# Part of the final RMSNorm's scaling moved from VectorE to GpSimd in a decoder layer with a mixture of experts

**Trace summary.** How to read it: one execution, slowest core, us unless ns; L and a number is a source line. 1 busy time by engine, 2 the same in 40 slices (tenths; PEclk the granted TensorE clock), 3 DMA queues, 4 the chain that set the end, 5 groups by cost and what they waited for, 6 DMA issues and landing times.

```text
span 1274.6 us, 21688 instructions
## 1 busy us (share of the span) xinstructions
PE 1061.8 (83%) x8152; PEld 619.0 (49%) x8153; DVE 488.8 (38%) x852; ACT 285.0 (22%) x355; POOL 43.2 (3%) x72
## 2 busy tenths in 40 slices
PE   9999999999998777767778888767667788876775
PEld 8999987878886332322323333222223233332232
DVE  5546799875535222222222222222222222222233
ACT  5333455255512111111111111111111111111112
POOL 1201030020000000000000000000000000000000
PEclk9999999999998888877889999887978789998798
DMA  8546633535678999999999999999999999999986
GB/s 330 175 165 205 199 134 132 198 133 205 257 289 372 398 427 428 429 430 428 428 428 429 428 428 428 428 429 428 430 429 429 428 428 428 429 428 428 414 372 253
DMA packets 59503, 448.81 MB, mean 352 GB/s; under 512 B 4110, under 2 KB 4240, under 8 KB 35792
## 3 DMA queue, kind: packets, MB, share of 16 engines
q1 hardware_dynamic: 58464, 446.71, 85.0%
q0 software_dynamic: 720, 0.60, 0.5%
q10 hardware_dynamic: 288, 1.06, 0.2%
HBM read 446.25 MB, written 2.10 MB: 352 GB/s over the span
## 4 chain that ended last, share of the span: by engine, by line
PE 47%; DMA 41%; DVE 6%; issue 3%; ACT 2%; SPq 1%; DVEq 0%; ACTq 0%
DMA wbuf<-in_ffn_w_down 39%; PE bank L1745 9%; PE bank L1783 9%; PE bank L1416 8%; PE bank L1537 6%; PE bank L1498 4%; PE bank L1795 2%; PE bank L1727 2%; PE bank L1470 2%; DVE w_split L935 2%; PE bank L1447 1%; DVE arena L953 1%; SPq L463 1%; PE bank L1736 1%; DMA wbuf<-in_w_out 1%
## 5 line engine op out<-in xcount | busy, mean ns | idle before, releaser
L1359 DVE TENSOR_TENSOR y<-bank,y 128x512 f32<-128x512 f32 x240 | 146.2, 680 | 265.5 <-PE bank L1795 265.5
L1783 PE MATMUL bank<-wbuf,arena 128*32 128x512 f32 (+1 forms) x960 | 171.7, 783 | 82.8 <-DMA wbuf<-in_ffn_w_down 82.8
L1745 PE MATMUL bank<-wbuf,arena 128*32 128x256 f32 (+1 forms) x1792 | 137.3, 438 | 31.7 <-issue 31.6
L935 DVE TENSOR_TENSOR w_split<-wbuf,w_split 128x4096 fp32r<-128x4096 f32 x29 | 128.4, 4428 | 78.1 <-ACT w_split L691 78.1
L1291 DVE TENSOR_TENSOR arena<-bank,arena 128x128 f32<-128x128 f32 (+1 forms) x30 | 9.4, 314 | 351.4 <-ACT arena L840 351.4
L691 ACT ACTIVATE w_split<-wbuf 128x4096 fp32r<-128x4096 f32 x29 | 105.2, 3627 | 144.5 <-DMA wbuf<-in_w_in 117.3
L1783 PEld LDWEIGHTS bank<-wbuf,arena 128*32 128x32 f32 (+1 forms) x960 | 37.1, 133 | 188.4 <-DMA wbuf<-in_ffn_w_down 116.8
L1745 PEld LDWEIGHTS bank<-wbuf,arena 128*32 128x32 f32 (+1 forms) x1792 | 70.8, 123 | 102.3 <-issue 76.1
L1795 PE MATMUL bank<-arena 32*128 32x512 f32 (+1 forms) x480 | 96.2, 644 | 26.6 <-ACT arena L845 26.6
L1745 PE MATMUL bank<-hT,arena 128*32 128x256 f32 (+1 forms) x432 | 83.1, 498 | 33.1 <-issue 33.1
L835 ACT ACTIVATE arena<-bank 128x256 f32<-128x256 f32 (+1 forms) x30 | 12.6, 419 | 406.2 <-PE bank L1745 406.2
(11 more groups left out here) (348 smaller groups left out, 1136.9 us busy)
## 6 DMA issues: line engine op xcount, KB each, us to landing
wbuf<-in_ffn_w_down SPq DMA_DIRECT2D x60, 2048.0 KB, 21.8
wbuf<-in_ffn_w_gate SPq DMA_DIRECT2D x30, 2048.0 KB, 19.0
wbuf<-in_ffn_w_up SPq DMA_DIRECT2D x30, 2048.0 KB, 23.4
wbuf<-in_w_in SPq DMA_DIRECT2D x21, 2048.0 KB, 7.5
gate_second<-in_ffn_w_gate SPq DMA_DIRECT2D x15, 2048.0 KB, 24.3
hT<-in_ffn_w_gate SPq DMA_DIRECT2D x15, 2048.0 KB, 18.9
arena<-in_ffn_w_up SPq DMA_DIRECT2D x15, 2048.0 KB, 23.4
up_second<-in_ffn_w_up SPq DMA_DIRECT2D x15, 2048.0 KB, 28.8
```

The lines of the kernel that those rows point to most:

```text
L935: V.tensor_tensor(w_split[:, j % 3, 0, :], wbuf[:, j % 3, 0, :], w_split[:, j % 3, 1, :].bitcast(F32), ALU.subtract).then_inc(w_lo_made, 1)
L1359: V.tensor_tensor(cols, bank[SCATTER_BANK[s]][:, :], cols, ALU.add).then_inc(y_added, 1)
L1745: ins = mm(bank[4][S * j:S * (j + 1), 0:width], xTe[:, kk * S:(kk + 1) * S], weights[j // (J // 2)][:, a:a + width], start=(kk == 0), stop ...
L1783: ins = mm(bank[6 + g][S * j:S * (j + 1), :], hTe[:, q * S:(q + 1) * S], wbuf[:, 2, q // 2, a:a + COLS], start=(q == 0), stop=(q == QF - 1 ...
```

**Starting point.**

| what | value |
|---|---|
| time of the kernel, median | 1276.96 us |
| the profiled execution's own time | 1276.38 us |
| its span in the trace | 1274.6 us |
| last of VectorE's adds into `y` ends | 1264.74 us |
| first tile's sum of squares is there | 1264.39 us |
| second tile's last partial sum is there | 1266.97 us |
| VectorE's 1024-column piece of the first tile's second half | 1267.08 to 1268.35 us |
| GpSimd busy in the whole kernel | 43.2 us (3%) |
| stores of the result | 5, of 512, 512, 512, 256 and 256 KB |

**Reference program.**

```python
def rmsnorm(x, g):
    xf = x.astype(jnp.float32)
    y = xf * lax.rsqrt(jnp.mean(xf * xf, axis=-1, keepdims=True) + EPS)
    return (y * g.astype(jnp.float32)).astype(x.dtype)
...
        x = x + hier_moe(rmsnorm(x, norm2_g[l]), router_group_w[l], ...)
    return rmsnorm(x, final_norm_g)
```

**Patch.** The second half of tile 0 and the last quarter of tile 1 are scaled by GpSimd, in two operations in place: a multiply by the norm weight as soon as the sums of squares have read the columns, and a multiply by the reciprocal once VectorE has made it. VectorE keeps the first half of tile 0 and the first three quarters of tile 1, and signals each reciprocal. SyncE waits for two counters, with the stores in the same order as before.

```diff
-            stores = [(0, slice(0, D // 2)), (0, slice(D // 2, D))] + [(1, cols) for cols in OUT_COLS]
-            for n, (t, cols) in enumerate(stores):
-                sp.wait_ge(out_made, n + 1)
+            stores = [(0, slice(0, D // 2), out_made, 1), (0, slice(D // 2, D), out_made_pool, 1),
+                      (1, OUT_COLS[0], out_made, 2), (1, OUT_COLS[1], out_made, 3), (1, OUT_COLS[2], out_made_pool, 2)]
+            for t, cols, made, needed in stores:
+                sp.wait_ge(made, needed)
                 sp.dma_start(out_v[:, t, cols], y[:, t, cols]).then_inc(out_stored, 16)
...
+            pool.wait_ge(final_g_in, 16)
+            for t, cols in ((0, slice(D // 2, D)), (1, OUT_COLS[2])):
+                pool.wait_ge(sumsq3, 4 if t else 1)
+                step(nc.gpsimd.tensor_tensor(y[:, t, cols], y[:, t, cols], final_g[:, cols], ALU.mult))
+                pool.wait_ge(r3_made, t + 1)
+                nc.gpsimd.tensor_scalar(y[:, t, cols], y[:, t, cols], r3[:, t:t + 1], None,
+                                        ALU.mult).then_inc(out_made_pool, 1)
...
             dve.wait_ge(root3, 1)
-            link(V.reciprocal(r3[:, 0:1], rt3[:, 0:1]))
+            V.reciprocal(r3[:, 0:1], rt3[:, 0:1]).then_inc(r3_made, 1)
+            dve.wait_ge(r3_made, 1)
             finish(0, slice(0, D // 2))
             dve.wait_ge(sumsq3, 4)
             V.tensor_reduce(ss3[:, 4:5], ss3[:, 1:4], AX_X, ALU.add).then_inc(summed3, 1)
-            finish(0, slice(D // 2, D))
             dve.wait_ge(root3, 2)
-            link(V.reciprocal(r3[:, 1:2], rt3[:, 1:2]))
-            for cols in OUT_COLS:
+            V.reciprocal(r3[:, 1:2], rt3[:, 1:2]).then_inc(r3_made, 1)
+            dve.wait_ge(r3_made, 2)
+            for cols in OUT_COLS[0:2]:
                 finish(1, cols)
```

More of the change, by code:

```diff
@@ L365, in hybrid_layer @@
         root3 = sem("root3")
+        r3_made = sem("r3_made")
         out_made = sem("out_made")
+        out_made_pool = sem("out_made_pool")
         out_stored = sem("out_stored")
```

**Predicted.** The bound was the tail's scaling pieces, VectorE and GpSimd taking turns: 3.2 + 5.35 = 8.6 us, last piece near 1272.9 instead of 1271.08, stores following. So 1276.96 + 1.8 = 1278.8 us, range 1276.6 to 1280.4.

**Outcome.** New time over old: 1.0019, so close to no change.

The changed kernel took 1278.74 us (median of 22 runs, 1276.47 to 1282.18) against 1276.61 us for the kernel before (22 runs beside them, 1274.23 to 1281.43): ratio 1.0019, 95% interval 1.0010 to 1.0027, so 2.1 us slower by the medians.

The account below looks back on a forecast made before the run.

Parts of the forecast that it names:

- GpSimd starts at once when the sum of squares is there and holds VectorE's first piece back: At the tail, GpSimd's first multiply begins at about 1264.45 us and delays VectorE's first scaling piece to 1266.85.
- scaling costs GpSimd what a copy of as many columns costs: GpSimd's one-input passes at the tail: 1.06 us for 1024 columns, about 0.6 for 512, within 5.35 us of GpSimd work.
- all of VectorE's remaining 3.2 us add to GpSimd's: At the tail the engines take turns: VectorE's 3.2 us and GpSimd's 5.35 add up to 8.6, last piece near 1272.9.
- The prediction's strongest rival: Tail pieces overlap after all, GpSimd's second tile piece ends near 1270.6 us, and the kernel takes 1276.5; no separate chance given.
- the stores had gaps and follow the last piece: Output stores at the tail have slack, so the last store lands 3.5 us after the last scaling piece.
- The prediction's sum: Tail work of 8.6 us moves the last piece from 1271.08 to near 1272.9, adding 1.8 us to the kernel.
- the second tile's root waited for VectorE's second 1024-column piece: Before the change, the second tile's root waited for the piece ending at 1268.35 us; now it need not.

**Why the prediction was right, and where its steps were wrong.**

Times "behind the root" are counted from the start of ScalarE's square root for the first tile, in each kernel's own trace. The result goes out in five stores, which SyncE issues in a fixed order.

The main cause: GpSimd has the second half of the first tile ready 6.3 us after the start of the first root, where VectorE had it ready 3.9 us after. It is the second store, three others wait behind it in SyncE's order, and from it on the 1536 KB of these four stores run without a pause, for 4.0 to 4.2 us. That moves the end from 10.2 to 12.3 us behind the root. It was shown by the kernel before with nothing but that store held back by 2.1 us: all pieces made as early as ever, no work on GpSimd, and the end at 12.1. The way back is shown by giving the first tile's half back to VectorE, with only the second tile's quarter on GpSimd: the end is at 10.9. Giving back only the second tile's quarter brought nothing (12.4). These ends are read from one trace for each kernel; the times of these experiments, whose single executions spread over 5 us and more, don't separate them from the kernel before (ratio 1.0010, 0.9998 to 1.0022, for the kernel with the store held back).

The prediction said 1278.8 us, 1.8 us slower, within 0.2%; measured were 1278.74 us and 2.1 us slower, ratio 1.0019 (1.0010 to 1.0027). The time and its side came out, and the ratio lies within the 0.2% that had a chance of 0.76, though its interval reaches past it. The way there was right only in part, and that the number fits so well is luck: wrong sizes cancelled, and the path was another.

- That GpSimd starts at once when the sum of squares is there and holds VectorE's first piece back: right. Its multiply ran 0.11 to 2.46 us behind the root (estimated 2.4 us long, measured 2.35), and VectorE's piece took 2.95 us instead of 1.29, ending 1.08 behind it. By the Trainium skill ("SBUF — State Buffer", section "Who interferes with whom") a VectorE instruction with two SBUF inputs contends with a GpSimd instruction that reads SBUF. The trace agrees, and each of the two engines can be the one that is held: with only the second tile's quarter on GpSimd, its 512-column multiply took 2.35 us instead of 1.25 where VectorE's piece had begun 0.05 us ahead of it.
- That scaling costs GpSimd what a copy of as many columns costs, 1.06 and 0.6 us: wrong. With VectorE's pieces left out the scaling took 2.85 and 1.56 us, and 2.79 and 1.49 with a plain number as the factor. The copy had run on 4 partitions and the scaling runs on 128, but that alone doesn't explain it: a copy of 256 columns on 128 partitions took 0.39 us, where the scaling would take about 0.9 (estimate from its 1.56 and 2.85). GpSimd's own work is 2.35 + 2.85 + 1.25 + 1.56 = 8.0 us, not 5.35. This is the term that was most mis-sized.
- That all of VectorE's remaining 3.2 us add to GpSimd's: wrong, and by nearly as much the other way. VectorE's two pieces of the second tile ran while GpSimd scaled, in 2.09 us for 1536 columns where 1.94 is the time alone. GpSimd lost 0.85 us to VectorE in the whole tail (3.70 instead of 2.85). So the last piece came 8.0 + 0.85 + 0.3 for the start and the gaps = 9.2 us behind the root; the prediction had it at 1272.9 - 1264.42 = 8.5. The prediction's strongest rival had such an overlap, and a gain of 0.5 us by it, but with 5.35 us of work on GpSimd; with 8.0 nothing is gained.
- That the stores had gaps and follow the last piece: wrong. There was one gap, ahead of the second store; behind it the data ran without a pause in both kernels, up to about 1.2 us ahead of the end. The prediction's sum was built on the last piece, and with the second tile's quarter given back to VectorE the last piece went back from 9.2 to 6.9 and the end did not move. The sum came out near the truth because the last piece and the second store are late by nearly the same, 2.5 and 2.3 us: the prediction had 8.5 for the last piece and 3.5 from there to the end, 12.0, and the changed kernel has 9.16 and 3.18, 12.3.
- That the second tile's root waited for VectorE's second 1024-column piece: misread, without effect on the sum. In the kernel before the root ran beside that piece, from 1267.20 us; it was VectorE's reciprocal, at 1268.28, that waited for it.
- Of the second store's 2.3 us, 1.5 are GpSimd's two passes as such (ready 5.4 us behind the root with VectorE's pieces left out) and 0.85 the scaling's wait for VectorE.
- The gain that the change does bring, VectorE done 6.3 instead of 6.7 us behind the root, is worth nothing: neither the second store nor the last piece is VectorE's any longer.

By the Trainium skill ("GPSIMD Engine Reference", section 3.1) GpSimd takes about twice VectorE's time for an elementwise operation on two tensors (1.96 times for a float32 add of 2048 columns). The rows roughly agree: 2.35 us for the multiply of 1024 columns against 1.28 for VectorE's piece of 1024 columns, 1.8 times, though that piece does both factors in one pass. With the second pass GpSimd needs 5.2 us for what costs VectorE 1.28, four times as much.

**What to carry to other kernels.**

At a tail that ends in stores, work out both limits: when the last piece is ready, and when the data behind each store has drained; a late piece early in the order of the stores makes ready pieces behind it wait, and where their data then runs to the end without a pause it costs nearly its whole delay (2.1 us late, 1.9 us at the end). Cutting work off for a second engine pays only if that engine is done with it by the time the first would have been: GpSimd, with two passes where VectorE has one, took 5.2 us beside 1.28, and even undisturbed it had its half of the first tile ready 5.4 us behind the root, where VectorE had it ready at 3.9. Size an operation from the same operation or measure it alone; a copy of as many columns was off by a factor of 2.7.

**What the runs showed of the hardware that had not been expected.**

- GpSimd's one-input scaling is slower than its two-input multiply: 2.85 against 2.35 us for 1024 columns, 1.56 against 1.25 for 512; a factor given as a number hardly changes it (2.79, 1.49).
- GpSimd's scaling does not keep VectorE's two-input pieces out for its whole length. In the changed kernel it ended 2.73 us after VectorE's first piece had, at 1266.60 us, nearly its 2.85 alone, so it seems to have got going there; a 1024-column piece of VectorE that began inside it, at 1267.23, took 1.43 us instead of 1.28. With the second tile's quarter alone on GpSimd, a 512-column piece of VectorE beside the scaling took 1.17 us instead of 0.74. GpSimd's multiplies did hold VectorE's 1024-column pieces: each time such a piece, 1.28 us alone, ended 1.08 us behind the multiply. The Trainium skill ("SBUF — State Buffer", section "Who interferes with whom") states a wait for the whole instruction for VectorE's two-port modes; with these two-input pieces the traces show such a wait beside the multiply and not beside the scaling. The number of inputs on GpSimd's side doesn't explain it: in the kernel before, a two-input operation of VectorE beside GpSimd's one-input copies, 2.08 us long, also ended 1.08 us behind the last copy. Why the scaling differs was not tried.
